# Five eighths of an adaLN modulation moved from the start of the kernel into the first feed-forward loop

## The edit

The first three of the eight slabs (columns 0 to 3455) stay at the start, and `modT`, `Amod` and `Gmod` are then formed for the first sub-layer alone. Columns 3456 to 9215 are read as 23 slabs of 256 columns (the last has 128), into the two `wobuf` buffers, by a hook at the end of each pass of j in the first feed-forward: two slabs at j = 0, one at each later j. Each is 16 matmuls of two columns into the same PSUM bank as before. The modulation of the two later sub-layers is formed after the first feed-forward.

```diff
-        for s in range(8):
+        for s in range(3):
             bi = s % 2
             tr.dma('pool', wada_buf[bi], wada_v[:, :, s * 1152:(s + 1) * 1152], "wada%d" % bi,
                    writes=["wada%d" % bi])
...
+        def mods_finalize(n):
+            lo, hi = 24 * n, 24 * (n + 1)
             for i in range(2):
-                tr.op('dve', lambda e, n=n, i=i: e.scalar_tensor_tensor(
+                tr.op('dve', lambda e, i=i: e.tensor_tensor(out=modT[:, lo:hi, i], in0=psm[:, lo:hi, i], in1=badaT[:, lo:hi],
+                                                           op=ALU.add),
+                      reads=["P7", "badaT"], writes=["modT"])
...
+        mods_finalize(0)
+
+        ADA_B0 = 3456
+        ADA_NSLAB = (9 * D - ADA_B0 + 255) // 256
+
+        def ada_slab(sbi):
+            c0 = ADA_B0 + 256 * sbi
+            ncol = min(256, 9 * D - c0)
+            bi = cnt['wo'] % 2
+            cnt['wo'] += 1
+            wob = wobuf[bi][:, :, :].rearrange("p a b -> p (a b)")[:, 0:2048].rearrange("p (k n) -> p k n", k=8)
+            tr.dma('pool', wob[:, :, 0:ncol], wada_v[:, :, c0:c0 + ncol], "wo%d" % bi, writes=["wo%d" % bi])
+
+            def f(e):
+                ins = None
+                for cc in range(ncol // 128):
+                    ch = c0 // 128 + cc
+                    for kc in range(8):
+                        ins = e.matmul(psm[:, ch, :], wob[:, kc, cc * 128:(cc + 1) * 128], scond[:, kc, :],
+                                       start=(kc == 0), stop=(kc == 7))
+                return ins
+            tr.op('pe', f, reads=["wo%d" % bi, "scond"], writes=["P7"])
...
-        def ffn(n, win_d, wout_d):
+        def ffn(n, win_d, wout_d, hook=None):
...
+                if hook is not None:
+                    hook(j)
...
-        ffn(0, w1in_d, w1out_d)
+        def ada_hook(j):
+            for sbi in ([0, 1] if j == 0 else [j + 1]):
+                if sbi < ADA_NSLAB:
+                    ada_slab(sbi)
+        ffn(0, w1in_d, w1out_d, hook=(ada_hook if STAGE >= 2 else None))
+        if STAGE >= 2:
+            mods_finalize(1)
+            mods_finalize(2)
```

More of the change, by code:

```diff
@@ L193, in build_program @@
             tr.op('pe', f, reads=["wada%d" % bi, "scond"], writes=["P7"])
[L194 to L198, removed]
-            for i in range(2):
-                tr.op('dve', lambda e, n=n, i=i: e.scalar_tensor_tensor(
+        def mods_finalize(n):
+            lo, hi = 24 * n, 24 * (n + 1)
+            for i in range(2):
+                tr.op('dve', lambda e, i=i: e.tensor_tensor(out=modT[:, lo:hi, i], in0=psm[:, lo:hi, i], in1=badaT[:, lo:hi],
+                                                           op=ALU.add),
+                      reads=["P7", "badaT"], writes=["modT"])
+            for i in range(2):
+                tr.op('dve', lambda e, i=i: e.scalar_tensor_tensor(
                     out=Amod[:, n, i, :], in0=modT[:, (3 * n + 1) * 8:(3 * n + 2) * 8, i], scalar=1.0,
                     in1=gT[:, n, :], op0=ALU.add, op1=ALU.mult), reads=["modT", "gT"], writes=["Amod"])
-                tr.op('dve', lambda e, n=n, i=i: e.tensor_scalar(
+                tr.op('dve', lambda e, i=i: e.tensor_scalar(
                     out=Gmod[:, n, i, :], in0=modT[:, (3 * n + 2) * 8:(3 * n + 3) * 8, i],
```

## The program it belongs to

```python
def layer(x, cond, p, lb, lam_init, ctx_cache=None, rope=None):
    m = (jax.nn.silu(cond) @ p['w_ada'] + p['b_ada']).reshape(cond.shape[0], N_MOD, D_MODEL)[:, :, None, :]
    sh1, sc1, g1, sh2, sc2, g2, sh3, sc3, g3 = [m[:, j] for j in range(N_MOD)]
    h = rms_norm(x, p['norm_ffn1']) * (1.0 + sc1) + sh1
    x = x + 0.5 * g1 * swiglu(h, p['w_ffn1_in'], p['w_ffn1_out'])
    h = rms_norm(x, p['norm_mix']) * (1.0 + sc2) + sh2
    mix, k_ctx, v_ctx, s_ctx = token_mix(h, p, lb, lam_init, ctx_cache, rope)
    x = x + g2 * mix
    h = rms_norm(x, p['norm_ffn2']) * (1.0 + sc3) + sh3
    x = x + 0.5 * g3 * swiglu(h, p['w_ffn2_in'], p['w_ffn2_out'])
    return x, k_ctx, v_ctx, s_ctx
```

## Where the time went without the edit

| | |
|---|---|
| time, median of 3 runs | 1891.24 us (1889.49 to 1892.79) |
| profiled execution, own time | 1889.13 us |
| its span, slowest core | 1888.1 us (cores: 1872.1 to 1888.1 us) |
| TensorE busy with matmuls | 1235.6 us (65%) |
| VectorE, ScalarE, GpSimd busy | 505.9, 532.0, 241.9 us |
| w_ada transfer, share of the chain of waits | 6% |

### Its profile

One profiled execution on the slowest core, in us unless ns is written; L12 is line 12 of the kernel. 1 busy time (PEld: TensorE's weight loads), 2 busy tenths in 40 slices (PEclk: granted clock), 3 DMA queues, 4 the chain that ended last, 5 costly groups with the idle time before them and its releaser, 6 DMA issues.

```text
span 1888.1 us, 22015 instructions; the slowest of 8 cores (1872.1 to 1888.1 us)
## 1 busy us (share of the span) xinstructions
PE 1235.6 (65%) x6920; PEld 632.0 (33%) x7012; DVE 505.9 (27%) x1142; ACT 532.0 (28%) x1051; POOL 241.9 (13%) x211
## 2 busy tenths in 40 slices
PE   0113999999447466353743863945737585999999
PEld 0111455555124233231422321322312242555555
DVE  0005112111444252433412122132231235221111
ACT  0004211100443343423411452543536404111100
POOL 0022000000420021212012012011020022000000
PEclk9999999999675757656566565656555587999999
DMA  9992333422100101011060001000000031333343
GB/s 212 173 165 45 56 57 56 76 46 47 23 9 18 34 9 28 15 23 23 15 100 33 16 1 37 1 6 20 1 12 15 1 56 23 56 56 58 63 105 99
DMA packets 40161, 89.22 MB, mean 47 GB/s; under 512 B 6576, under 2 KB 17136, under 8 KB 40048
## 3 DMA queue, kind: packets, MB, share of 16 engines
q0 software_dynamic: 25568, 67.54, 21.7%
q1 hardware_dynamic: 14480, 20.25, 3.5%
HBM read 142.21 MB, written 13.11 MB: 82 GB/s over the span
## 4 chain that ended last, share of the span: by engine, by line
PE 54%; DMA 12%; DVE 12%; issue 9%; ACT 8%; POOL 3%; another core or an unknown queue 2%; DVEq 0%; ACTq 0%; POOLq 0%; SPq 0%
PE ps L262 10%; PE ps L285 10%; PE ps L265 10%; PE ps L470 7%; DMA arena<-w_ada 6%; PE ps L701 6%; PE ps L717 4%; DMA wbuf<-wmix 3%; DVE scratch L233 2%; PE ps L718 2%; PE ps L872 2%; DMA so<-Sfm 1%; ACT hT_s L237 1%; DVE om L732 1%
## 5 line engine op out<-in xcount | busy, mean ns | idle before, releaser
L262 PE MATMUL ps<-hT_s,wbuf 128*128 128x512 bf16 (+1 forms) x1035 | 214.8, 349 | 21.9 <-DVE arena L271 13.1
L470 PE MATMUL ps<-hT_s,wbuf 128*128 128x512 bf16 (+1 forms) x654 | 163.1, 413 | 90.8 <-DMA wbuf<-wmix 75.5
L265 PE MATMUL ps<-hT_s,wbuf 128*128 128x512 bf16 (+1 forms) x1037 | 212.2, 346 | 1.0
L705 ACT ACTIVATE arena<-ps,maskb_s 128x256 bf16<-128x256 f32 x384 | 172.1, 478 | 103.4 <-PE ps L701 101.6
L285 PE MATMUL ps<-arena,wobuf 128*128 128x512 bf16 (+1 forms) x1040 | 189.9, 343 | 0.8
L271 DVE TENSOR_TENSOR arena<-scratch,ps 128x512 bf16<-128x512 f32 x132 | 78.9, 599 | 314.6 <-ACT scratch L269 314.6
L269 ACT ACTIVATE scratch<-ps 128x512 f32<-128x512 f32 x132 | 69.2, 526 | 319.2 <-PE ps L265 319.2
L262 PEld LDWEIGHTS ps<-hT_s,wbuf 128*128 128x128 bf16 x1056 | 101.7, 99 | 120.9 <-issue 36.1
L717 PE MATMUL ps<-scratch,arena 128*128 128x130 bf16 x400 | 107.9, 280 | 41.0 <-DVE om L732 41.0
L265 PEld LDWEIGHTS ps<-hT_s,wbuf 128*128 128x128 bf16 x1056 | 104.1, 99 | 88.5 <-issue 0.8
L285 PEld LDWEIGHTS ps<-arena,wobuf 128*128 128x128 bf16 x1056 | 103.2, 98 | 87.1
(11 more groups left out here) (147 smaller groups left out, 1383.6 us busy)
## 6 DMA issues: line engine op xcount, KB each, us to landing
arena<-w_ada POOLq DMA_DIRECT2D x8, 2304.0 KB, 27.1
wbuf<-w1in POOLq DMA_DIRECT2D x22, 512.0 KB, 5.1
wbuf<-w2in POOLq DMA_DIRECT2D x22, 512.0 KB, 5.1
wbuf<-wmix POOLq DMA_DIRECT2D x18, 512.0 KB, 5.2
wobuf<-w1out POOLq DMA_DIRECT2D x8, 704.0 KB, 6.2
wobuf<-w2out POOLq DMA_DIRECT2D x8, 704.0 KB, 7.5
xT_s<-xT SPq DMA_DIRECT2D x8, 640.0 KB, 22.1
yT<-xT_s SPq DMA_DIRECT2D x8, 640.0 KB, 4.3
```

Source lines behind the costliest of these rows:

```text
L262: e.matmul(pg[:, 0:N], wbuf[bi][:, kc, 0:128], hT[:, kc, t0:t0 + N], start=(kc == 0), stop=(kc == 7))
L265: ins = e.matmul(pu[:, 0:N], wbuf[bi][:, kc, 128:256], hT[:, kc, t0:t0 + N], start=(kc == 0), stop=(kc == 7))
L470: ins = e.matmul(P[k][:, 0:N], wbuf[bi][:, kc, half * 128:(half + 1) * 128], hT[:, kc, t0:t0 + N], start=(kc == 0), stop=(kc == 7))
L705: tr.op('act', lambda e: e.activation(out=ET[ui % 2][:, ki, :], in_=P[k][:, 0:256], func=AF.Exp, bias=bias, scale=0.125), reads=["P%d" % k ...
```

## On the chip

The kernel now needs 3.1% less time.

The changed kernel takes 1834.19 us (median of 8 runs) against 1892.71 us (median of 10 runs of the kernel before); the ratio is 0.9691 with a 95% interval of 0.9673 to 0.971, 58.5 us less. The medians take in a few disturbed runs; the ratio leaves them out. The profiled execution took 1831.51 us, its slowest core spans 1830.4 us.

What follows compares the result with a forecast made beforehand. The prediction took the start as bound by loading and the loop as TensorE-bound. Its terms, -70.6 (earlier start) - 1 (finalize) + 10.3 (matmuls) + 3.5 (switching) + 1 (wait), gave -56.8 us: 1834 us, range 1822 to 1850.

Steps and rivals of the forecast that it cites:

- The main cause: At the start, TensorE waits for slab loads; with three slabs kept, everything from the norm on starts 70.6 us earlier.
- The loop's price: First feed-forward loop: 10.3 us for 360 moved matmuls, 3.5 us for switching, perhaps 1 us wait at j = 2.
- a switch of 0.15 us for each slab: In the loop, each slab's extra switch and semaphore were allowed 0.15 us, 23 times, 3.5 us.
- The first wait: Loop over j: weight tile and slab, issued two passes ahead, cause no steady wait, perhaps 1 us at j = 2.
- The late forming of the modulation: After the first feed-forward: the late finalize hides behind GpSimd's squares, so no time was added for it.
- The shorter forming ahead of the first norm: Finalize ahead of the first norm shrinks by about 1 us, with fewer, shorter VectorE operations.
- The strongest rival: Loop: transfers run one after another, 15.5 us a pass instead of 8.95, kernel near 1963 us; chance of slower 0.04.

## Looking back

### Why the prediction was right

The forecast was 1834 us, 56.8 us less than before, and 1834.19 us was measured, 58.5 us less. **The main cause is the one it named: at the start TensorE waited for the loads of five modulation slabs that the first sub-layer doesn't need, and in the loop those loads run behind work that TensorE has anyway.** The first feed-forward matmul came 71.7 us earlier on the mean of the cores (176.0 to 104.3 us); 71.6 us had been forecast. With only those five transfers left out and all matmuls kept at the start, it came at 117.6 us and the kernel's ratio was 0.9675, so the transfers and not the matmuls were the price: 58.4 us against the 9.9 us that the matmuls of the five slabs still took.

The Trainium skill, "DMA: Bandwidth & Descriptors", section Specifications, gives about 358 GB/s as the limit of HBM per core. The trace agrees, a little below it: in the kernel before TensorE began on the last slabs at 90.24, 105.28, 118.46, 132.40 and 146.53 us, 14.07 us apart on the mean, and the 1024 x 1152 values of 4 bytes that a slab reads from HBM are 335 GB/s in 14.07 us.

That the total came out this close is luck, since its terms erred in both directions: the loop was forecast 8.0 us too dear, the second norm 3.9 us too cheap, and 4.7 us more came in the mixer.

- **The loop's price was forecast too high**: 14.8 us (10.3 for the matmuls, 3.5 for switching, 1 for a first wait), measured 6.8 us. The step that failed was that the narrow matmuls add their own time to each pass, and a switch of 0.15 us for each slab on top. TensorE had stood still about 0.29 us at the end of each steady pass: the last token tile has 256 tokens, and in its 1.74 us ScalarE and VectorE don't quite empty the banks of the 512-token tile before it. The kernel before shows it, here in the last matmuls of one pass (L265), the VectorE operation that reads the long tile's bank (L271) and the first matmuls of the next pass (L262). VectorE frees the bank at 310.69 + 0.69 = 311.38 us, and the next pass begins at 311.53 us instead of 310.36 + 0.87 = 311.23 us, where the short tile's matmuls end:

```profile
310.36 1.04 PE L265 MATMUL ps<-hT_s,wbuf 128*128 128x256 bf16 x8
310.69 0.69 DVE L271 TENSOR_TENSOR arena<-scratch,ps 128x512 bf16<-128x512 f32 x1 [2.77 <-ACT scratch L269]
311.53 1.89 PE L262 MATMUL ps<-hT_s,wbuf 128*128 128x512 bf16 x8
```

  A slab takes 0.40 us of TensorE from its first matmul to the next wide one, with no switch beyond that, and 0.29 us of it fall into that wait, so a pass grew by 0.11 us only (8.95 to 9.06 us). With the slab moved behind the first token tile, where it can't fill the wait, the wait was back and a pass took 9.35 us, the full 0.40 us more.
- **The first wait was forecast too low**: 1 us at j = 2, and about 5.3 us were lost in the passes of j = 1 and 2 on the slowest core (23.36 us for two passes that took 17.89 us before, 0.2 us of it the two slabs). Two things were missed. GpSimd issues in program order, so a slab that waits for its buffer held back a weight tile whose buffer was free; issued ahead of the norm, that tile caused no wait and the loop fell from 214.1 to 210.4 us. And behind the wait, about 2.8 us, the granted clock was 0.57 of full speed over 4 us (between the two levels, 1.2 and 2.4 GHz), and the next eight wide matmuls took about 3.2 us instead of 1.7 us.
- **The late forming of the modulation was forecast as hidden, and cost 3.9 us.** The forecast looked at GpSimd's squares, which the next norm needs, and overlooked the barrier that makes TensorE wait for all of VectorE. The wait grew by about 2.4 us (1.08 to 3.44 us on the slowest core), and behind it the clock was at its lower level, so seven of the next eight matmuls took 3.19 us instead of 1.67 us. With the same operations placed behind the first output chunk, the stretch was back at 35.4 us (35.3 us before the change, 39.2 us after).
- **The shorter forming ahead of the first norm, forecast as 1 us, gave nothing**: from the end of the modulation to the first feed-forward matmul it is 27.7 us in both kernels. The chain goes through GpSimd's 7 us square of the second token tile, on which VectorE stands too (last section).
- **The strongest rival, transfers one after another at their landing times (15.5 us a pass), did not come about.** Landing grew to 8.8 and 7.2 us, which would be 16 us for the two of a pass if one began where the other ended; a pass took 9.06 us, with the DMA engines busy 0.76 of the time. Transfers overlap, so landing times don't add up to throughput.

What remains is 4.7 us in the mixer. A second profile of the unchanged kernel has 996.2 us there, the first had 990.0 us and the changed kernel 994.7 us: nothing of it can be put down to the change. That taking away the two avoidable waits, which cost 3.7 and 3.8 us of their stages, shortens the whole kernel by as much was not shown. With the tile of j = 2 issued ahead of the norm the ratio was 0.9661, with the modulation formed earlier 0.9652, each with an interval that overlaps the changed kernel's 0.9673 to 0.971. With the slab moved behind the second token tile, which also takes away the wait for the tile of j = 2, the ratio was clear of it, 0.9633 (0.9617 to 0.9648). Its loop was 4.3 us shorter, but its mixer also 3.0 us, which is within the mixer's own spread.

### What to carry to other kernels

Load at the start only what the first stage reads, and let the rest run behind the first loop that TensorE bounds; the gain is read from the time at which the first stage's own data is done. Small matmuls are put where TensorE already waits for its banks, such as between a long tile and a pass that reuses its banks after a short tile, and can then cost a quarter of their time. Moved loads bring their queue and their finishing operations along: look at what stands behind them in the issue order, and which barrier waits for their last operation.

### What the runs showed of the hardware

Loads of 128 x 128 weights, each with a matmul of two columns, follow each other at 0.40 us / 16 = 25 ns in the loop and at 11.89 us / 432 = 27.5 ns when 432 of them ran at the start without a break, though the records there show 104 ns for each load and 165 ns for each matmul (96 and 163 ns in the loop). The Trainium skill, "TensorE: Matmul & The Clock Gate", section Back-to-back issue gap, gives an issue floor of about 25 ns for an isolated matmul of 1 to 64 columns, without its weight load. The loop came to that figure with a load before each matmul.

The clock fell after one wait and not after another that was longer. In the kernel after, the wait for the weight tile of j = 2, at the start of that pass of the first loop, was 2.62 us on core 1, and the clock stayed at 1.00. On core 6 the row has 2.56 us (about 2.3 us, since the record of the first of the eight matmuls is missing), and the clock was at 0.63 over the 4 us that follow. The rows are the first eight matmuls of the pass on core 1 and on core 6, then a window for each (window, length, busy time and count of PE, PEld, DVE, ACT and POOL, granted clock, DMA share, GB/s):

```profile
136.21 1.89 PE L286 MATMUL ps<-hT_s,wbuf 128*128 128x512 bf16 x8 [2.62 <-DMA wbuf<-w1in]
138.16 2.29 PE L286 MATMUL ps<-hT_s,wbuf 128*128 128x512 bf16 x7 [2.56 <-DMA wbuf<-w1in]
```

```profile
136.21:140.21 4.00, 4.00 (x19) 1.86 (x20) 0.00 (x0) 0.18 (x1) 0.00 (x0) 1.00 1.19 167
138.00:142.00 4.00, 3.84 (x12) 1.46 (x14) 0.00 (x0) 0.00 (x0) 0.00 (x0) 0.63 1.24 159
```

At the second norm, ahead of the mixer, the windows of the slowest core in the kernel before and then in the kernel after, and last the first matmuls of the norm on core 2 in the kernel after:

```profile
479.40:483.40 4.00, 1.67 (x7) 0.71 (x8) 0.00 (x0) 1.92 (x2) 1.87 (x1) 1.00 0.01 2
```

```profile
419.00:423.00 4.00, 3.19 (x7) 0.88 (x6) 0.00 (x0) 0.49 (x1) 0.43 (x1) 0.50 0.00 0
```

```profile
417.48 1.89 PE L247 MATMUL ps<-scratch,ones_bf 128*128 128x512 bf16 x8 [3.44 <-DVE Gmod L204]
```

After about 1.08 us without work the clock was still full; after 3.44 us it was at half, 1.2 GHz, so on this core 2.4 us more of waiting cost about 4 us. On core 2 the wait was 3.44 us too, and the next eight matmuls still took 1.89 us, as at full clock: the length of the wait alone does not decide it.

A VectorE operation on 128 x 4 values took as long as GpSimd's square of 4096 values per partition. The first two rows are of the kernel after, at the start of the first norm, the last two of the same place in the kernel before:

```profile
80.80 7.01 POOL L240 TENSOR_TENSOR scratch<-xT_s 128x4096 bf16<-128x4096 f32 x1 [30.28 <-PE ps L247]
80.85 6.99 DVE L382 TENSOR_SCALAR oml<-lb 128x4 f32<-128x4 f32 x1 [1.69 <-ACT lb L381]
152.17 7.01 POOL L216 TENSOR_TENSOR scratch<-xT_s 128x4096 bf16<-128x4096 f32 x1 [19.98 <-PE ps L223]
153.43 5.78 DVE L356 TENSOR_SCALAR oml<-lb 128x4 f32<-128x4 f32 x1 [1.69 <-ACT lb L355]
```

In the kernel after it began 0.05 us after GpSimd, in the kernel before 1.26 us after it; in both it ended 0.03 us after it. The Trainium skill, "SBUF — State Buffer", section SBUF: two separate sides, calls the port pair that the two engines share an exclusive lock, held for a whole instruction, on which the other engine fully blocks; on VectorE's side it names operations in a two-port performance mode, or with two SBUF inputs while GpSimd reads SBUF. These rows agree, though no run here took one of the two engines' operations away or shows in which mode this VectorE operation ran. Not every VectorE operation waits so: in the kernel after an update of `xT` from PSUM, begun at 413.12 us in the middle of another square (409.33 to 416.34 us), took 0.75 us, the same as the one at 408.37 us, before that square.
